# Moving RMSNorm statistics, gate columns and convolution stages in a conditioned decoder block on eight cores

## The chip, the cores and the metric

The kernel runs on the eight cores of one Trainium2 chip. The batch has 4 sequences of 8192 tokens; each core owns one half of one sequence, 4096 tokens. No core talks to another. The metric is device time in microseconds of the slowest core. Every core has TensorE (matmuls and transposes into eight PSUM banks), VectorE, ScalarE, GpSimd, and SyncE, which here only issues DMAs. In the profile they are called PE, DVE, ACT, POOL and SP.

## The reference, cut to what matters

Each token has 1024 channels. The block is computed as follows, with all sums over channels unless said otherwise:

```python
h = rms_norm(x, norm_mix_g) * (1 + sc1) + sh1
glu_in, qk_in, v, o_pre, if_pre, merge_pre = split(h @ w_in + b_in)
a = glu_in[..., :1024] * sigmoid(glu_in[..., 1024:])
a = silu(layer_norm(causal_depthwise_conv(a, 31 taps)))     # over channels
y_conv = a @ w_conv_pw + b_conv_pw
q, k = split(silu(causal_depthwise_conv(qk_in, 4 taps)))
hm = mlstm_chunkwise(q, k / 16, v, i_gate, f_gate)          # 4 heads of 256, running state
y_mlstm = sigmoid(o_pre) * (normalised hm per head * mlstm_norm_g)
y = (sigmoid(m1) * y_conv + sigmoid(m2) * y_mlstm) @ w_out
x = x + g1 * y
h = rms_norm(x, norm_ffn_g) * (1 + sc2) + sh2
x = x + g2 * ((silu(h @ w_gate) * (h @ w_up)) @ w_down)
out = rms_norm(x, final_norm_g)
```

`rms_norm` divides a token by the root of the mean of its squared channels. The mLSTM carries a 256 x 256 state per head along the sequence, so its chunks come one after the other.

## The kernel before, in words

A core works through tiles of 512 tokens: first eight tiles of the first half of its sequence (the prologue, which only builds up the mLSTM state and, in its last tile, the convolution's halo), then eight main tiles that give the output. In a tile j counts four groups of 128 tokens, which are also the chunks of the mLSTM; cc counts eight groups of 128 channels.

Engine code is recorded operation by operation and emitted in the order of recording. Each engine runs its own list in that order. Dependencies come from keys that name tiles, such as `("x", xb, j)` or `("big", i)`: a reader waits for the last writer, and a writer for the last writer and its readers. So every instruction in the profile stands at line 156 (a DMA at 153, a wait of a queue at 138), and groups are told apart by the names of their tiles. Nothing reorders the lists: the text of the program is the schedule. DMAs other than the prologue's weight preparation are all issued by SyncE, in program order, and a DMA whose buffer is not free holds up those behind it.

A main tile runs as follows:
- `qk_part` for the queries, then `glu_part`, which fills `aT`.
- `final_norm` of the tile before (statistics on ScalarE, scaling by VectorE in place in `xt`, a 2 MB store), and `load_x` of the next tile's x into the same buffer.
- `gates_B`: nine small TensorE products bring the gate values into columns, and VectorE copies them into `gcol` and `iob`.
- `mlstm_all(True)`. For each chunk: `ml_A(j + 1)` (key transposes, scores), `ml_B(j)` (the chunk's outputs and the state's update), `ml_Cpre(j)` (statistics of the heads on VectorE, a square root and the scaling into `hmtok` on ScalarE) and `ml_Ctr(j - 1)` (TensorE transposes `hmtok`, VectorE copies it to `hmT`). Between these stand the convolution stages. `conv_stage(cc)` does 31 taps as matmuls with diagonal matrices that SyncE loads into `dgbuf`, writes the result into `big`, and adds to two PSUM sums for the LayerNorm. Two stages go with each chunk: one ahead of `ml_Cpre(j)`, one behind it. `conv_finish` comes after everything else: mean and inverse deviation, then for each of the eight channel groups a subtraction and a multiplication on VectorE and a Silu on ScalarE.
- `merge_part`: for each channel group three projections of `hT` and one of the normalized convolution (`bank<-big,wr`), with sigmoids on ScalarE (`tmpf<-bank,cols_sb`).
- `resid_proj("out")`: 64 matmuls into four banks for each half of the channels; VectorE adds them to `xt`.
- `front` of the next tile: `rmsnorm_T` (four squares with accumulated sums, a root, a reciprocal on VectorE, then per j a scaling into one of two `xsb` buffers, eight transposes, and eight evictions into `hT`), the keys' `qk_part`, `gates_part`, `v_part`.
- `rmsnorm_T` for the feed-forward part, `ffn_up`, `resid_proj("dn")`.

All statistics share `ssq` and `rstd`, and use `xsb[1]` as the place for the squares. The lists that ScalarE and VectorE run have the table load of ScalarE in them too: it stands where the kind of function changes.

Of the kernel before, what the change touches and what calls it, by code (L numbers as in the profile page):

```python
# [9 lines left out]
BF16 = mybir.dt.bfloat16  # L10
AF = mybir.ActivationFunctionType
ALU = mybir.AluOpType
AX = mybir.AxisListType

D = 1024
# [3 lines left out]
EPS = 1e-6  # L19
# [160 lines left out]
def build(NS, NP):  # L180
# [26 lines left out]
    S = Sched(NDS)  # L207

    with ExitStack() as es:
        def sb(name, shape, dt=F32):  # L210
            return es.enter_context(nc.sbuf_tensor(name, shape, dt))
# [35 lines left out]
        Gf = sb("Gf", [128, D])  # L247
# [8 lines left out]
        xts = [sb(f"xt{i}", [128, 4, D]) for i in range(2)]  # L256
        xsb = [sb(f"xsb{i}", [128, D], BF16) for i in range(2)]
        junk = xsb[1]
        ptmp = sb("ptmp", [128, T])
        ssq = sb("ssq", [128, 4])  # L260
        rstd = sb("rstd", [128, 4])
        dg = [sb(f"dg{i}", [128, 128]) for i in range(4)]
        hT = sb("hT", [128, 8, T], BF16)
        aT = sb("aT", [128, 8, T + 30], BF16)
# [179 lines left out]
        def wload(src, keys, r0, nr, c0, ncol):  # L444
# [4 lines left out]
            S.dma("sp", lambda e: e.dma_start(out=v, in_=src[r0:r0 + nr * 128, c0:c0 + ncol].rearrange("(k p) n -> p k n", p=128)), r=keys, w=[sk])  # L449
            return v, sk  # L450

        def rmsnorm_T(Gc, shc_off, xb, dst=None):
            xt = xts[xb]
            if dst is None:
                dst, dkey = hT, (lambda fc: [("hT", fc)])
            else:
                dkey = lambda fc: [("hmT", j) for j in range(4)]
            mkey, gkey = ("modc1", "G1c") if shc_off == 0 else ("modc2", "G2c")
            for j in range(4):
                S.act(lambda e: e.activation(out=junk[:], in_=xt[:, j, :], func=AF.Square, accum_out=ssq[:, j:j + 1]), r=[("x", xb, j)], w=[("xs", 1), "ssq"])  # L460
            S.act(lambda e: e.activation(out=rstd[:], in_=ssq[:], func=AF.Sqrt, scale=1.0 / D, bias=EPS), r=["ssq"], w=["rstd"])
            S.dve(lambda e: e.reciprocal(out=rstd[:], in_=rstd[:]), r=["rstd"], w=["rstd"])
            bks = [nb(hold=True) for _ in range(4)]
            for j in range(4):
                xs, xsk = xsb[j % 2], ("xs", j % 2)
                S.act(lambda e: e.activation(out=xs[:], in_=xt[:, j, :], func=AF.Copy, scale=rstd[:, j:j + 1]), r=[("x", xb, j), "rstd"], w=[xsk])
                for fc in range(8):
                    b, bk = bks[fc // 2]
                    col = ((fc % 2) * 4 + j) * 128
                    S.pe(lambda e: e.transpose(out=b[:].bitcast(BF16)[:, col:col + 128], in_=xs[:, fc * 128:(fc + 1) * 128], identity=identb[:]), r=[xsk, "identb"], w=[bk])  # L470
            for fc in range(8):
                b, bk = bks[fc // 2]
                src = b[:].bitcast(BF16)[:, (fc % 2) * 512:(fc % 2 + 1) * 512]
                if (fc // 2) % 2 == 0:
                    S.act(lambda e: e.activation(out=dst[:, fc, :], in_=src, func=AF.Identity, scale=Gc[:, fc:fc + 1], bias=modc[:, shc_off + fc:shc_off + fc + 1]), r=[mkey, gkey], w=dkey(fc) + [bk])
                else:
                    S.dve(lambda e: e.tensor_scalar(out=dst[:, fc, :], in0=src, scalar1=Gc[:, fc:fc + 1], scalar2=modc[:, shc_off + fc:shc_off + fc + 1], op0=ALU.mult, op1=ALU.add), r=[mkey, gkey], w=dkey(fc) + [bk])
            rel(*[k for _, k in bks])
# [60 lines left out]
        def conv_stage(cc):  # L539
            (bs1, ks1), (bs2, ks2) = cvs["s1"], cvs["s2"]  # L540
            bc, bck = nb()
            for hf in range(2):
                taps = [hf * 16 + jl for jl in range(16 if hf == 0 else 15) if hf * 16 + jl >= NPOOL + NDVE]
                if not taps:
                    continue
                dg_, dgk = dgload(cc, hf)
                for j in taps:
                    jl = j - hf * 16
                    S.pe(lambda e: e.matmul(bc[:], lhsT=dg_[:, jl * 128:(jl + 1) * 128], rhs=aT[:, cc, j:j + T], start=(j == NPOOL + NDVE), stop=(j == 30)), r=[dgk, ("aT", cc)], w=[bck])
            yc = big[:, cc * 512:(cc + 1) * 512]  # L550
            yk = [("big", 2 * cc), ("big", 2 * cc + 1)]
            sq, sqk = tmp()
            S.act(lambda e: e.activation(out=yc, in_=bc[:], func=AF.Identity, bias=C("convb", cc), scale=1.0), r=["cols"], w=yk + [bck])
            S.act(lambda e: e.activation(out=sq[:], in_=bc[:], func=AF.Square, bias=C("convb", cc), scale=1.0), r=["cols"], w=[sqk, bck])
            S.pe(lambda e: e.matmul(bs1[:], lhsT=onesf[:], rhs=yc, start=(cc == 0), stop=(cc == 7)), r=yk + ["onesf"], w=[ks1])
            S.pe(lambda e: e.matmul(bs2[:], lhsT=onesf[:], rhs=sq[:], start=(cc == 0), stop=(cc == 7)), r=[sqk, "onesf"], w=[ks2])
            S.pool(lambda e: e.tensor_copy(out=aT[:, cc, 0:30], in_=aT[:, cc, T:T + 30]), r=[("aT", cc)], w=[("aT", cc)])
# [91 lines left out]
        def gates_B():  # L649
            bt, btk = nb()  # L650
            for j in range(4):
                S.pe(lambda e, j=j: e.transpose(out=bt[:, j * 8:j * 8 + 4], in_=g_w[:, j * 128:(j + 1) * 128], identity=ident[0:4, 0:4]), r=["g_i", "ident"], w=[btk])
                S.pe(lambda e, j=j: e.transpose(out=bt[:, j * 8 + 4:j * 8 + 8], in_=g_d[:, j * 128:(j + 1) * 128], identity=ident[0:4, 0:4]), r=["g_nb", "ident"], w=[btk])
            S.pe(lambda e: e.matmul(bt[:, 32:48], lhsT=ones1[0:4, :], rhs=g_iod[:], start=True, stop=True), r=["ones1", "g_iod"], w=[btk])
            S.dve(lambda e: e.tensor_copy(out=gcol[:], in_=bt[:, 0:32]), w=["gcol", btk])
            S.dve(lambda e: e.tensor_copy(out=iob[:], in_=bt[:, 32:48]), w=["iob", btk])
# [118 lines left out]
        def mlstm_all(full, kb=8, vsrc=None, vkeyf=None):  # L775
            ctxs = [None] * 4
            if full:
                conv_begin()
            ctxs[0] = ml_A(0, full, kb)
            for j in range(4):  # L780
                if j < 3:
                    ctxs[j + 1] = ml_A(j + 1, full, kb)
                ml_B(ctxs[j], full, vsrc, vkeyf)
                if full:
                    conv_stage(2 * j)
                    ml_Cpre(ctxs[j])
                    conv_stage(2 * j + 1)
                    if j > 0:
                        ml_Ctr(ctxs[j - 1])
            if full:  # L790
                ml_Ctr(ctxs[3])
                conv_finish()

        def merge_part():
            hmT_all = [("hmT", j) for j in range(4)]
# [61 lines left out]

        def final_norm(st, xb):
            xt = xts[xb]
            for j in range(4):  # L860
                S.act(lambda e: e.activation(out=junk[:], in_=xt[:, j, :], func=AF.Square, accum_out=ssq[:, j:j + 1]), r=[("x", xb, j)], w=[("xs", 1), "ssq"])
            S.act(lambda e: e.activation(out=rstd[:], in_=ssq[:], func=AF.Sqrt, scale=1.0 / D, bias=EPS), r=["ssq"], w=["rstd"])
            S.dve(lambda e: e.reciprocal(out=rstd[:], in_=rstd[:]), r=["rstd"], w=["rstd"])
            for j in range(4):
                S.dve(lambda e: e.scalar_tensor_tensor(out=xt[:, j, :], in0=xt[:, j, :], scalar=rstd[:, j:j + 1], in1=Gf[:], op0=ALU.mult, op1=ALU.mult), r=[("x", xb, j), "rstd", "Gf"], w=[("x", xb, j)])
            S.dma("sp", lambda e: e.dma_start(out=out_d[st * T:(st + 1) * T, :].rearrange("(j p) d -> p j d", p=128), in_=xt[:]), r=[("x", xb, j) for j in range(4)], out=True)

        def load_x(src, st, xb):
# [49 lines left out]
        def front(xb):  # L918
            rmsnorm_T(G1c, 0, xb)
            qk_part(list(range(8, 16)))  # L920
            gates_part()
            v_part()

        front(xi % 2)
        pending_final = None
        for st in range(NS):
            xb = xi % 2
            nxt = st + 1 < NS
            qk_part(list(range(0, 8)))
            glu_part(True)  # L930
            if pending_final is not None:
                final_norm(*pending_final)
                pending_final = None
            if nxt:
                load_x(xm, st + 1, (xi + 1) % 2)
            gates_B()
            mlstm_all(True)
            merge_part()
            resid_proj("out", xb)
            if nxt:  # L940
                front((xi + 1) % 2)
            rmsnorm_T(G2c, 16, xb, dst=hmT)
            ffn_up()
            resid_proj("dn", xb)
            pending_final = (st, xb)
            xi += 1
# [84 lines left out]
```

How the kernel before makes its waits and increments, by code:

```python
        def run_engine(ename, eng):  # L131
            waited = {}
            def wait(sem_key, sem, val):
                if waited.get(sem_key, 0) >= val:
                    return
                waited[sem_key] = val
                eng.wait_ge(sem, val)
            for op in ops:
                if op.eng != ename:
                    continue
                for d in sorted(op.deps):
                    dop = ops[d]
                    if dop.dma:
                        wait(dop.dsem, dsems[dop.dsem], dop.dval)
                    else:
                        wait(dop.eng, sems[dop.eng], dop.cnt)
                if op.dma:
                    if op.dprev > 0:
                        wait(op.dsem, dsems[op.dsem], op.dprev)
                    name, a, k = op.fn
                    getattr(eng, name)(*a, **k).then_inc(dsems[op.dsem], 16)
                else:
                    name, a, k = op.fn
                    ins = getattr(eng, name)(*a, **k)
                    if op.sig:
                        ins.then_inc(sems[ename], 1)
            if ename == "sp":
                for k, v in out_waits.items():
                    wait(k, dsems[k], v)
```

## Time and profile before

| what | us |
|---|---|
| median of three runs | 5225.34 |
| lowest and highest of them | 4832.0, 5380.37 |
| the profiled execution | 4832.0 |
| its span on the slowest core | 4830.4 |
| TensorE busy | 3711.0 (77%) |
| ScalarE busy | 1602.5 (33%) |
| VectorE busy | 1388.5 (29%) |

The profile is of one execution, the lowest of the three, and shows its slowest core; the cores are within 0.6% of each other. A line of a timeline gives start and duration in microseconds from the span's start, engine, operation, `out<-in` by the program's names without buffer numbers, shape and count, and in square brackets how long the engine had stood idle before it and for what. TensorE's clock has two levels, and the granted clock (PEclk) of a stretch says how much of it ran at which: 1.00 is 2.4 GHz throughout, 0.50 is 1.2 GHz.

### The profile page before, as it was taken

How to read it: one execution, taken by the hardware profiler on the slowest of the kernel's cores; microseconds unless marked ns; L12 is line 12 of the kernel's file. 1: busy time of each engine (PE TensorE's matmuls, PEld its weight loads, DVE VectorE, ACT ScalarE, POOL GpSimd, SP SyncE). 2: the span in 40 equal slices, each digit the busy share in tenths (PEclk: the TensorE clock that was granted, in tenths of full speed). 3: DMA queues.
4: the chain of work that ended last, by engine and by line, in shares of the span. 5: the costliest groups of instructions: out<-in, count | busy, mean ns of one | idle time of the engine just before them, and what ended most of it. 6: DMA issues, size and time to landing. Idle time of an engine off the chain costs nothing.

```text
span 4830.4 us, 69606 instructions; the slowest of 8 cores (4802.1 to 4830.4 us)
## 1 busy us (share of the span) xinstructions
PE 3711.0 (77%) x19072; PEld 1810.0 (37%) x19072; DVE 1388.5 (29%) x3325; ACT 1602.5 (33%) x2798; POOL 208.3 (4%) x334
## 2 busy tenths in 40 slices
PE   1555655768888878877897779787978797889778
PEld 1333333334434334433443334333433343344333
DVE  2123333332332233124212421242134113411341
ACT  1233533434342234233413341334133423332331
POOL 1111211300000000000000000000000000000000
PEclk9777777778999899989898989898989898989989
DMA  9966676534343424343444334433534352434334
GB/s 161 146 118 136 147 139 143 152 101 114 88 114 99 142 88 123 109 135 92 114 116 125 105 96 138 120 105 91 147 103 127 85 147 97 114 105 127 112 98 127
DMA packets 717422, 573.14 MB, mean 119 GB/s; under 512 B 21488, under 2 KB 660592, under 8 KB 716400
## 3 DMA queue, kind: packets, MB, share of 16 engines
q1 hardware_dynamic: 676944, 502.07, 36.8%
q0 software_dynamic: 40096, 66.61, 9.4%
q8 instruction: 161, 2.64, 0.2%
q14 instruction: 221, 1.81, 0.1%
HBM read 576.49 MB, written 65.55 MB: 133 GB/s over the span
## 4 chain that ended last, share of the span: by engine, by line
PE 68%; DVE 11%; DMA 8%; ACT 8%; issue 4%; DVEq 1%; another core or an unknown queue 0%; ACTq 0%; SPq 0%; POOL 0%; POOLq 0%
PE bank L156 68%; ACT xsb L156 3%; DMA wr<-s_in 2%; DMA wr<-w_ada 2%; DVE big L156 2%; DVE dgbuf L156 1%; DMA dgbuf<-s_dg 1%; DVE Cst L156 1%; ACT big L156 1%; DMA out<-xt 1%; DVE xt L156 1%; ACT L156 1%; DVE g_lf L156 1%; ACT hT L156 1%; DMA s_in<-w_in 1%
## 5 line engine op out<-in xcount | busy, mean ns | idle before, releaser
L156 PE MATMUL bank<-hT,wr 128*128 128x512 bf16 x4288 | 1018.2, 393 | 144.1 <-DMA wr<-s_in 86.7
L156 PEld LDWEIGHTS bank<-hT,wr 128*128 128x128 bf16 x4288 | 428.8, 101 | 694.4 <-issue 227.9
L156 PE MATMUL bank<-hmT,wr 128*128 128x512 bf16 x2816 | 623.2, 385 | 45.7 <-DVE hmT L156 45.7
L156 PE MATMUL bank<-aT,dgbuf 128*128 128x512 bf16 x1984 | 454.2, 387 | 56.0 <-DMA dgbuf<-s_dg 47.6
L156 PEld LDWEIGHTS bank<-hmT,wr 128*128 128x128 bf16 x2816 | 278.2, 99 | 388.8 <-issue 66.9
L156 ACT ACTIVATE tmpf<-bank,cols_sb 128x512 f32<-128x512 f32 x328 | 223.7, 687 | 444.3 <-PE bank L156 437.9
L156 ACT ACTIVATE qkb<-bank,cols_sb 128x512 bf16<-128x512 f32 x200 | 137.9, 690 | 543.3 <-PE bank L156 541.0
L156 PEld LDWEIGHTS bank<-aT,dgbuf 128*128 128x128 bf16 x1984 | 193.8, 99 | 312.6 <-issue 99.9
L156 PE MATMUL bank<-wr,hT 128*128 128x256 bf16 x2048 | 306.4, 299 | 0.0
L156 PE MATMUL bank<-wr,big 128*128 128x512 bf16 x1408 | 305.2, 379 | 0.0
L156 DVE TENSOR_TENSOR big<-bank,tmpf 128x512 bf16<-128x512 f32 x176 | 121.8, 692 | 510.4 <-PE bank L156 493.6
L156 ACT ACTIVATE tmpf<-bank 128x512 f32<-128x512 f32 x176 | 105.1, 597 | 471.2 <-PE bank L156 471.1
L156 PE MATMUL bank<-qkb,dqbuf 128*128 128x512 bf16 x800 | 211.8, 388 | 59.6 <-DMA dqbuf<-s_dq 50.4
L156 ACT ACTIVATE big<-bank,cols_sb 128x512 f32<-128x512 f32 x64 | 44.0, 687 | 552.7 <-PE bank L156 552.7
L156 PEld LDWEIGHTS bank<-wr,hT 128*128 128x128 bf16 x2048 | 195.0, 105 | 68.6 <-issue 11.8
L156 PE MATMUL bank<-big,wr 128*128 128x512 bf16 x512 | 134.4, 410 | 101.2 <-ACT big L156 101.2
L156 DVE TENSOR_TENSOR_SCAN g_nb<-g_one,g_lf 4x128 f32<-4x128 f32 x64 | 26.4, 413 | 636.8 <-ACT g_lf L156 631.8
L156 DVE SCALAR_TENSOR_TENSOR Cst<-Cst,iob,bank 128x512 f32<-128x512 f32 x256 | 175.3, 742 | 113.8 <-PE bank L156 113.8
L156 PE MATMUL bank<-identb,xsb 128*128 128x128 bf16 x768 | 96.0, 303 | 139.3 <-ACT xsb L156 137.9
L156 PEld LDWEIGHTS bank<-wr,big 128*128 128x128 bf16 x1408 | 137.7, 98 | 166.2
L156 ACT ACT_TABLE_LOAD x101 | 129.6, 1283 | 156.2 <-PE bank L156 110.0
L156 DVE TENSOR_TENSOR xt<-bank,xt 128x512 f32<-128x512 f32 x128 | 79.5, 684 | 345.8 <-PE bank L156 345.8
(154 smaller groups left out, 3760.8 us busy)
## 6 DMA issues: line engine op xcount, KB each, us to landing
wr<-s_in SPq DMA_DIRECT2D x332, 512.0 KB, 6.7
wr<-s_up SPq DMA_DIRECT2D x176, 512.0 KB, 4.4
dgbuf<-s_dg SPq DMA_DIRECT2D x128, 512.0 KB, 3.3
wr<-s_dn SPq DMA_DIRECT2D x176, 256.0 KB, 2.7
dqbuf<-s_dq SPq DMA_DIRECT2D x100, 256.0 KB, 5.2
xt<-xp SPq DMA_DIRECT2D x8, 2048.0 KB, 9.6
xt<-xm SPq DMA_DIRECT2D x8, 2048.0 KB, 8.9
wr<-s_pw SPq DMA_DIRECT2D x32, 512.0 KB, 4.1
```

Of the source, the lines that this page charges most:

```text
L156: ins = getattr(eng, name)(*a, **k)
```

## The change

The statistics become a function of their own, `rms_stats(xb, si)`, with three sets of `ssq` and `rstd` and their own buffer `sqj` for the squares. Those of the next tile's first norm are called right behind `mlstm_all(True)`, ahead of `merge_part`; `rmsnorm_T` then finds them done. The feed-forward norm and the final norm compute theirs where they did. `gates_B` moves to the end of `front`. The convolution stages are dealt to the chunks as 2, 3, 3, 0, and `conv_finish` moves from the end to ahead of `ml_Cpre(3)`.

```diff
+        def rms_stats(xb, si):
+            xt = xts[xb]
+            ssq_, sk_ = ssqs[si], ("ssq", si)
+            rstd_, rk_ = rstds[si], ("rstd", si)
+            for j in range(4):
+                S.act(lambda e: e.activation(out=sqj[:], in_=xt[:, j, :], func=AF.Square, accum_out=ssq_[:, j:j + 1]), r=[("x", xb, j)], w=["sqj", sk_])
+            S.act(lambda e: e.activation(out=rstd_[:], in_=ssq_[:], func=AF.Sqrt, scale=1.0 / D, bias=EPS), r=[sk_], w=[rk_])
+            S.dve(lambda e: e.reciprocal(out=rstd_[:], in_=rstd_[:]), r=[rk_], w=[rk_])
+            if si == 0:
+                stats_done[xb] = True
...
         def rmsnorm_T(Gc, shc_off, xb, dst=None):
-            for j in range(4):
-                S.act(lambda e: e.activation(out=junk[:], in_=xt[:, j, :], func=AF.Square, accum_out=ssq[:, j:j + 1]), r=[("x", xb, j)], w=[("xs", 1), "ssq"])
-            S.act(lambda e: e.activation(out=rstd[:], in_=ssq[:], func=AF.Sqrt, scale=1.0 / D, bias=EPS), r=["ssq"], w=["rstd"])
-            S.dve(lambda e: e.reciprocal(out=rstd[:], in_=rstd[:]), r=["rstd"], w=["rstd"])
+            si = 0 if shc_off == 0 else 1
+            rstd, rk = rstds[si], ("rstd", si)
+            if not (si == 0 and stats_done.get(xb)):
+                rms_stats(xb, si)
+            stats_done[xb] = False
...
                 ml_B(ctxs[j], full, vsrc, vkeyf)
                 if full:
-                    conv_stage(2 * j)
+                    for cc in ([0, 1], [2, 3, 4], [5, 6, 7], [])[j][:1]:
+                        conv_stage(cc)
+                    if j == 3:
+                        conv_finish()
                     ml_Cpre(ctxs[j])
-                    conv_stage(2 * j + 1)
+                    for cc in ([0, 1], [2, 3, 4], [5, 6, 7], [])[j][1:]:
+                        conv_stage(cc)
                     if j > 0:
                         ml_Ctr(ctxs[j - 1])
             if full:
                 ml_Ctr(ctxs[3])
-                conv_finish()
...
         def front(xb):
             v_part()
+            gates_B()
...
-            gates_B()
             mlstm_all(True)
+            if nxt:
+                rms_stats((xi + 1) % 2, 0)
             merge_part()
```

`final_norm` calls `rms_stats(xb, 2)` in the same place as its own statistics stood.

How the lists change is seen best at two places. The first is VectorE at the end of `mlstm_all(True)` of a main tile, before: the last of `ml_B(3)`, then `ml_Cpre(3)`, then the first of `conv_finish` (`tmpf<-mean_sb`).

```order
L156 SCALAR_TENSOR_TENSOR nst<-nst,iob,bank 128x2 x4
L156 BN_STATS st<-bank 128x6 x4
L156 BN_AGGR mv<-st 128x2 x4
L156 TENSOR_SCALAR sm<-sm 128x4
L156 TENSOR_TENSOR sm<-sm 128x4
L156 TENSOR_TENSOR sm<-sm,gcol 128x4
L156 TENSOR_TENSOR sm<-sm 128x4
L156 SCALAR_TENSOR_TENSOR sm<-sm,mv 128x4
L156 RECIPROCAL sm<-sm 128x4
L156 SCALAR_TENSOR_TENSOR sm<-mv,sm 128x4
L156 COPY hmT<-bank 128x8x128 x2
L156 SCALAR_TENSOR_TENSOR tmpf<-mean_sb 128x512
```

And in the changed kernel, from the last pair of `conv_finish` on; in front of these rows stand its other work and the four `nst`:

```order
L156 TENSOR_TENSOR big<-big,mean_sb 128x512
L156 TENSOR_TENSOR big<-big,rstd_sb 128x512
L156 BN_STATS st<-bank 128x6 x4
L156 BN_AGGR mv<-st 128x2 x4
L156 TENSOR_SCALAR sm<-sm 128x4
L156 TENSOR_TENSOR sm<-sm 128x4
L156 TENSOR_TENSOR sm<-sm,gcol 128x4
L156 TENSOR_TENSOR sm<-sm 128x4
L156 SCALAR_TENSOR_TENSOR sm<-sm,mv 128x4
L156 RECIPROCAL sm<-sm 128x4
L156 SCALAR_TENSOR_TENSOR sm<-mv,sm 128x4
L156 COPY hmT<-bank 128x8x128 x2
```

`ml_Cpre(3)` has moved behind the 19 operations of `conv_finish`, and the copies of both last `hmT` parts with it. On TensorE the transposes of `hmtok` for chunks 2 and 3 stand ahead of the merge's projections in both kernels.

The second place is ScalarE from the end of the recurrence to the next tile's norm, before (`sqj` and `xsb,ssq` are squares, `tmpf<-bank,cols_sb x24` the merge's sigmoids):

```order
L156 ACTIVATE big<-big,cols_sb 128x512 x8
L156 ACTIVATE tmpf<-bank,cols_sb 128x512 x24
L156 ACTIVATE xsb,ssq<-xt 128x1024 x4
L156 ACTIVATE rstd<-ssq 128x4
L156 ACTIVATE xsb<-xt,rstd 128x1024 x4
L156 ACTIVATE hT<-bank,modc,G1c 128x512 x4
```

And in the changed kernel:

```order
L156 ACTIVATE big<-big,cols_sb 128x512 x8
L156 ACTIVATE sm<-sm 128x4
L156 ACTIVATE hmtok<-bank,sm 128x256 x4
L156 ACTIVATE sqj,ssq<-xt 128x1024 x4
L156 ACTIVATE rstd<-ssq 128x4
L156 ACTIVATE tmpf<-bank,cols_sb 128x512 x24
L156 ACTIVATE xsb<-xt,rstd 128x1024 x4
L156 ACTIVATE hT<-bank,modc,G1c 128x512 x4
```

Chunk 3's root and `hmtok` now follow the Silus, and the next tile's squares and root have gone from behind the sigmoids to ahead of them.

## Rows read from the trace of the kernel before

**Rows 1.** The page's first line, whole program.

```profile
span 4830.4 us, 69606 instructions; the slowest of 8 cores (4802.1 to 4830.4 us)
```

**Rows 2.** Waits of TensorE, whole span: who for what, total us, times, longest.

```profile
PE bank L156 <- ACT big L156: 161.0, 72, 13.0
PE bank L156 <- ACT xsb L156: 137.9, 50, 8.5
```

**Rows 3.** Timeline of TensorE, sixth main tile, from `ml_B(3)` to the merge.

```profile
3636.21 0.27 PE L156 MATMUL bank<-vtok,tmpf 128*128 128x256 bf16 x1
...
3641.38 0.16 PE L156 MATMUL bank<-onesb,ktok 128*128 128x1 bf16 x1
...
3661.08 1.06 PE L156 MATMUL bank<-identb,hmtok 128*128 128x128 bf16 x16
...
3664.74 3.61 PE L156 MATMUL bank<-hT,wr 128*128 128x512 bf16 x16 [0.87 <-DVE tmpf L156]
3680.96 3.57 PE L156 MATMUL bank<-big,wr 128*128 128x512 bf16 x8 [12.61 <-ACT big L156]
```

**Rows 4.** Timeline of VectorE, same stretch.

```profile
3643.15 1.18 DVE L156 SCALAR_TENSOR_TENSOR nst<-nst,iob,bank 128x2 f32<-128x2 f32 x4
...
3648.38 0.17 DVE L156 SCALAR_TENSOR_TENSOR sm<-sm,mv 128x4 f32<-128x4 f32 x1
...
3663.01 0.68 DVE L156 SCALAR_TENSOR_TENSOR tmpf<-mean_sb 128x512 f32<-128x512 f32 x1
...
3679.11 0.69 DVE L156 TENSOR_TENSOR big<-big,rstd_sb 128x512 f32<-128x512 f32 x1
```

**Rows 5.** Timeline of ScalarE, same stretch.

```profile
3650.24 0.20 ACT L156 ACTIVATE sm<-sm 128x4 f32<-128x4 f32 x1
3651.08 2.54 ACT L156 ACTIVATE hmtok<-bank,sm 128x256 bf16<-128x256 f32 x4 [0.65 <-DVE sm L156]
...
3679.90 0.81 ACT L156 ACTIVATE big<-big,cols_sb 128x512 bf16<-128x512 f32 x1 [0.59 <-DVE big L156]
3680.73 1.28 ACT L156 ACT_TABLE_LOAD   x1
3682.02 1.84 ACT L156 ACTIVATE tmpf<-bank,cols_sb 128x512 f32<-128x512 f32 x3
```

**Rows 6.** Windows: stretch, length, busy PE, PEld, DVE, ACT, POOL, granted clock, DMA.

```profile
3681.00:3685.00 4.00, 4.00 (x10) 1.39 (x11) 1.50 (x3) 2.85 (x4) 0.00 (x0) 0.50 0.00 0
```

**Rows 7.** Timeline of TensorE, next tile's norm; last row the feed-forward norm.

```profile
3733.25 13.98 PE L156 MATMUL bank<-wr,qkT 128*128 128x512 bf16 x64
3750.64 2.05 PE L156 MATMUL bank<-identb,xsb 128*128 128x128 bf16 x16 [3.42 <-ACT xsb L156]
...
3758.20 6.46 PE L156 MATMUL bank<-hT,wr 128*128 128x512 bf16 x16 [3.11 <-ACT hT L156]
...
3821.86 2.05 PE L156 MATMUL bank<-identb,xsb 128*128 128x128 bf16 x16 [8.48 <-ACT xsb L156]
```

**Rows 8.** Timeline of VectorE: next tile's norm, and the start of the recurrence.

```profile
3739.78 2.48 DVE L156 TENSOR_TENSOR xt<-bank,xt 128x512 f32<-128x512 f32 x4 [4.71 <-PE bank L156]
...
3749.08 0.17 DVE L156 RECIPROCAL rstd<-rstd 128x4 f32<-128x4 f32 x1
...
4009.10 0.18 DVE L156 COPY gcol<-bank 128x32 f32<-128x32 f32 x1
```

**Rows 9.** Timeline of ScalarE, next tile's norm.

```profile
3732.37 1.05 ACT L156 ACTIVATE xsb<-xt 128x1024 bf16<-128x1024 f32 x1
...
3738.59 0.21 ACT L156 ACTIVATE rstd<-ssq 128x4 f32<-128x4 f32 x1
3749.35 2.19 ACT L156 ACTIVATE xsb<-xt,rstd 128x1024 bf16<-128x1024 f32 x2 [10.55 <-DVE rstd L156]
...
3754.55 3.19 ACT L156 ACTIVATE hT<-bank,modc,G1c 128x512 bf16<-128x512 bf16 x4 [0.61 <-PE bank L156]
```

**Rows 10.** The chain of waits behind the sixth tile's final norm: start, us, what.

```profile
4009.26 7.95 DMA out<-xt
...
4017.70 8.52 DMA dgbuf<-s_dg
```

More of the change, by code:

```diff
@@ L259, in build @@
         ptmp = sb("ptmp", [128, T])
-        ssq = sb("ssq", [128, 4])
-        rstd = sb("rstd", [128, 4])
+        ssqs = [sb(f"ssq{i}", [128, 4]) for i in range(3)]
+        rstds = [sb(f"rstd{i}", [128, 4]) for i in range(3)]
+        sqj = sb("sqj", [128, D], BF16)
         dg = [sb(f"dg{i}", [128, 128]) for i in range(4)]
@@ L450, in wload @@
             return v, sk
+        stats_done = {}
+        def rms_stats(xb, si):
[8 more added lines that the diff above has]
+                stats_done[xb] = True
         def rmsnorm_T(Gc, shc_off, xb, dst=None):
@@ L465, in rmsnorm_T @@
                 xs, xsk = xsb[j % 2], ("xs", j % 2)
-                S.act(lambda e: e.activation(out=xs[:], in_=xt[:, j, :], func=AF.Copy, scale=rstd[:, j:j + 1]), r=[("x", xb, j), "rstd"], w=[xsk])
+                S.act(lambda e: e.activation(out=xs[:], in_=xt[:, j, :], func=AF.Copy, scale=rstd[:, j:j + 1]), r=[("x", xb, j), rk], w=[xsk])
                 for fc in range(8):
@@ L859, in final_norm @@
             xt = xts[xb]
+            rms_stats(xb, 2)
+            rstd = rstds[2]
             for j in range(4):
[L861 to L865, printed above, removed]
+                S.dve(lambda e: e.scalar_tensor_tensor(out=xt[:, j, :], in0=xt[:, j, :], scalar=rstd[:, j:j + 1], in1=Gf[:], op0=ALU.mult, op1=ALU.mult), r=[("x", xb, j), ("rstd", 2), "Gf"], w=[("x", xb, j)])
             S.dma("sp", lambda e: e.dma_start(out=out_d[st * T:(st + 1) * T, :].rearrange("(j p) d -> p j d", p=128), in_=xt[:]), r=[("x", xb, j) for j in range(4)], out=True)
```

## The prediction

> **What bounds the kernel now.** I read the page first, then the list of waits, then the timelines of one main tile (the sixth of eight, 3.6 to 4.0 ms), and last the chain of waits around that tile's recurrence. The span is 4830.4 us [rows 1] inside a profiled execution of 4832.0. TensorE is the engine that everything else feeds, so the reader should look for the places where it stands idle and ask what ends each. The largest such sum in the waits is on ScalarE's `big` (161.0 us), the next on ScalarE's `xsb` (137.9 us) [rows 2]. Both recur once per tile, and the change touches both.
>
> The first is at the end of the convolution's LayerNorm. In [rows 3] TensorE finishes the last transposes at 3662, runs the first projections of the merge, and then stands for 12.61 us (0.87 before that) until the eight normalized channels are there: 13.5 us a tile. VectorE spends that time on `conv_finish`, from 3663.01 to 3679.80, 16.8 us [rows 4]. The second is the norm of the next tile: TensorE ends the output projection at 3747.23, and starts the next tile's projections at 3758.20, 11.0 us later [rows 7].
>
> **The change, part by part.**
>
> *The tail of the recurrence, each of 8 tiles.* The eight convolution stages now stand as 2, 3, 3 and 0 over the four chunks, and `conv_finish` stands ahead of `ml_Cpre(3)`. The stages are the same work; what moves is the cover. Before, the chunk-3 statistics (`ml_Cpre(3)`) ran on VectorE and ScalarE while TensorE had the last convolution stage, and the `hmtok` tile was ready at 3653.6 [rows 5], 7 us before TensorE came to transpose it. Now nothing follows `ml_B(3)` on TensorE but the two `ml_Ctr`, and the second waits for `ml_Cpre(3)`, which on VectorE is queued behind all of `conv_finish`. The first order piece shows it. The merge's projections, which need nothing from it, stand behind those transposes on TensorE.
>
> I lay the chain out from the start of `ml_B(3)` (3636.21 in [rows 3]):
> - VectorE is through with `ml_B(3)` when `nst` ends at 3644.33 [rows 4]: +8.1.
> - `conv_finish` on VectorE, with its wait for ScalarE's square root: 16.8 [rows 4], so +24.9.
> - The ten small operations of `ml_Cpre`, 3644.33 to 3648.55 [rows 4]: 4.2, so +29.1.
> - On ScalarE the root now comes after eight Silus, and so behind a table load, 1.28 [rows 5]; from the root to the end of `hmtok` 3650.24 to 3653.62, 3.4 [rows 5]. So +33.8, and TensorE's second transposes start at +33.9.
>
> TensorE itself is done with `ml_B(3)` at 3641.54 [rows 3], +5.3, and with the eight transposes of chunk 2 (16 take 1.06 in [rows 3]) at +5.8. It stands for 28.1 us, where it stood for 13.5. The normalized channels are then long ready, so the wait on `big` is gone, not added. Difference +14.6 us a tile, 8 tiles: **+117 us**. After the old wait TensorE ran at a granted clock of 0.50 [rows 6], the lower of its two levels (1.2 GHz), and 8 matmuls took 3.57 us [rows 3] where 64 take 13.98 at full clock [rows 7], so 1.8 lost. I take the same loss after the longer wait, that is 0. The bounds are 0 and another 8 slow matmuls, 1.8 x 8 = 14 us.
>
> The table load is a place where the Trainium skill speaks against the change. Before the merge's sigmoids the load at 3680.73 lasts 1.28, and the first sigmoid starts at 3682.02 [rows 5]. "ScalarE: Activation LUTs", section What ACT_TABLE_LOAD costs, adds a drain of about 1.38 us to each switch of set. By that rule the tail would be 8 x 1.38 = 11 us longer, an estimate of 4931. The row decides here: the last Silu ends at 3680.71, the load stands at 3680.73 and the sigmoid follows it [rows 5], with no room for a drain.
>
> *The next tile's statistics, 7 tiles.* The four squares and the root go from behind the merge to ahead of its sigmoids (second order piece). Despite the change's name they lie behind the recurrence on ScalarE, not beside it. Removed: VectorE's reciprocal was ready to run when the root ended at 3738.80 [rows 9], but it is queued behind the residual additions and ran at 3749.08 [rows 8]; so the first scaled `xsb` began at 3749.35 [rows 9], and TensorE's transposes at 3750.64 [rows 7]. Now the reciprocal is done during the merge, and both `xsb` buffers are filled during the output projection. TensorE transposes chunks 0 and 1 right at 3747.2. Chunk 2's scaling can start when chunk 0's transposes leave its buffer, 3747.8, and two scalings take 2.19 [rows 9], so chunk 3 is scaled by 3750.05 and the `hT` evictions begin near 3750.6 in place of 3754.55 [rows 9]. Gain 4.0 us, 7 tiles: **-28 us**. Two things bound it. The restart after it ran slowly, 16 matmuls in 6.46 [rows 7] against 3.5 at full clock; if the shorter pause keeps the clock up, 3.0 x 7 = 21 us more come back. If the pause does not shrink, the gain is 0. I take the gain without the clock, since TensorE is still idle for most of 7 us, and the 16 transposes after only 3.42 us of wait took 2.05 us [rows 7] against 1.06 [rows 3].
>
> "TensorE: Matmul & The Clock Gate", section Part 4: PE-mode transpose, says that transposes do not raise the clock. By it the 8 transposes ahead of the merge would run at the low level and help nothing, some 0.5 us a tile more, an estimate of 4924 for the whole.
>
> The price of the moved squares is on ScalarE ahead of the merge's first sigmoid: from 3732.37 to the root's 3738.80 [rows 9], less the table load of 1.28, 5.2 us. TensorE has up to 8 banks, two channels' worth (some 14 us), to run ahead, and used 3 of them before its old wait. I cost it at nothing; without that cover it would be 5.2 x 7 = 36 us.
>
> *The gate columns* (`gates_B`) move from ahead of the recurrence to behind `v_part`. On TensorE they are nine small products in front of a wait of 8.48 us [rows 7], and free. At the old place their two copies on VectorE stood behind the final norm, at 4009.10 [rows 8], so ScalarE's `ktok` and `Cbf` start earlier and `ml_B(0)` ends a microsecond or two sooner. That gains nothing: the first convolution stage waits for SyncE's queue, which runs output store 7.95, issue of the load of x, then the diagonal matrices 8.52 us, landed at 4026.2 [rows 10]. That chain hangs on the final norm's VectorE work, which does not move. What is late next is that DMA, so 0 for seven tiles; the first tile has no final norm and gains about 1 us.
>
> *The separate buffers* (`sqj`, `ssqs`, `rstds`) take waits away where ScalarE alone read and wrote in order: 0. The second norm's statistics stay where they were, with the 8.48 us.
>
> **Sum**: 4832 + 117 - 28 - 1 = **4920 us**, 1.8% above. This is against the profiled execution. The median of the three runs shown, 5225, lies 8% above that execution and the highest 11%, for reasons that the profile of one execution doesn't hold; the sum is for executions like the profiled one, and I forecast nothing about the others.
>
> **The rivals.**
> 1. *Slower by over 2%: the front does not give back.* Place: between output projection and next projections. If `xsb` of chunks 2 and 3, or the banks, hold the transposes as long as the reciprocal did, the 28 us stay lost: 4832 + 117 = 4949 (+2.4%). It decides once less than 2.7 us of the 4.0 a tile are had. For it: two buffers serve four chunks, and the banks of the second half are in VectorE's additions until the reciprocal at 3749.08 [rows 8]. Against it: the four banks that it takes are those of the first half, whose additions end at 3742.26 [rows 8].
> 2. *The merge starves.* The squares delay the first sigmoid and TensorE runs out of banks: up to 4920 + 36 = 4956. Against it: the 14 us of room.
> 3. *The tail does not grow.* If VectorE's work on `conv_finish` were done when `ml_B(3)` ends, the transposes would wait no longer than the projections did: 4832 - 28 - 1 = 4803 (-0.6%). The statistics' sums are complete before `ml_B(3)`, which speaks for it, but VectorE's order has `ml_B(3)` first.
> 4. *The change does what its placing aims at*, and `conv_finish` hides altogether: 4832 - 8 x 13.5 - 28 = 4696 (-2.8%). There is no TensorE work left behind the eighth stage but `ml_B(3)`, 5.3 us against a chain of 34.
>
> **How the numbers follow.** Forecast 0.62, rivals 0.14, 0.09, 0.10, 0.03, and 0.02 for none of these. The forecast's own range is 4899 (clock kept up in the front) to 4940 (the 14 us of slow restarts and a few more). A change of 2%, about what a measurement of this kernel can tell from none, is 97 us, or 4929, which cuts this range; I give 0.19 of its 0.62 to the upper side. Slower 0.19 + 0.14 + 0.09 = 0.42, faster 0.03 + 0.01 = 0.04, within 2% the remaining 0.54. The range takes the forecast and the first two rivals with a margin: 4880 to 4965; rivals 3 and 4 are outside.
>
> **What would show it.** In the profile after: TensorE's wait on `big` (161.0) falls to some 60, the 0.93 us of each stage; a new wait on `hmtok` of some 28 us stands 8 times, with `conv_finish` ahead of BN_STATS on VectorE. The 3.42 before the `xsb` transposes goes, and `hT` begins some 4 us sooner after the output projection. The wait on `dgbuf` ahead of the first stage stays. Wrong would be a wait on `hmtok` under 20 us, a fresh wait inside the merge, or a front pause that still measures 11 us.

## The result and the profile after

The changed kernel takes 4917.19 us, the median of 11 runs. Against the kernel before, its ratio is 1.0167, with a 95% interval of 1.014 to 1.0194: slower, by an amount well clear of noise, though under 2%. The median of the kernel before over all its runs, 5069 us, is no measure for this, since many of them fell in a slower state of the chip; all ratios, times and tiles below are of runs and cores outside that state, and where only one such run exists its ratio stands without an interval.

Two lines of the page of the changed kernel:

```profile
span 4914.5 us, 69673 instructions; the slowest of 8 cores (4884.2 to 4914.5 us)
...
PE 3690.6 (75%) x19072; PEld 1804.9 (37%) x19072; DVE 1390.7 (28%) x3325; ACT 1602.5 (33%) x2799; POOL 209.3 (4%) x334
```

The operations are the same. The span is 84 us longer than before (4830.4) and TensorE is busy 20 us less (3711.0 before), so it stands idle for 104 us more. TensorE's waits after, answering to [rows 2]:

```profile
PE bank L156 <- ACT hmtok L156: 222.2, 8, 28.1
...
PE bank L156 <- ACT xsb L156: 115.2, 48, 8.4
...
PE bank L156 <- DMA dgbuf<-s_dg: 60.0, 7, 11.4
PE bank L156 <- ACT big L156: 59.5, 64, 0.9
```

The wait on `big` has lost its eight long members, as forecast to "some 60". In their place stands a wait on `hmtok`, 8 times, 27.8 us each. The timeline of TensorE after, sixth main tile, from `ml_B(3)` to the merge, answers to [rows 3]:

```profile
3711.30 0.27 PE L156 MATMUL bank<-vtok,tmpf 128*128 128x256 bf16 x1
...
3716.89 0.21 PE L156 MATMUL bank<-onesb,ktok 128*128 128x1 bf16 x1
3717.14 1.01 PE L156 MATMUL bank<-identb,hmtok 128*128 128x128 bf16 x8
3745.48 1.01 PE L156 MATMUL bank<-identb,hmtok 128*128 128x128 bf16 x8 [27.32 <-ACT hmtok L156]
3746.28 6.63 PE L156 MATMUL bank<-hT,wr 128*128 128x512 bf16 x24
3752.75 1.89 PE L156 MATMUL bank<-big,wr 128*128 128x512 bf16 x8
```

From the start of `ml_B(3)` to the second transposes are 34.2 us; the prediction had 33.9. VectorE in the same stretch, answering to [rows 4]:

```profile
3718.49 1.18 DVE L156 SCALAR_TENSOR_TENSOR nst<-nst,iob,bank 128x2 f32<-128x2 f32 x4
3719.58 0.68 DVE L156 SCALAR_TENSOR_TENSOR tmpf<-mean_sb 128x512 f32<-128x512 f32 x1
...
3735.67 0.69 DVE L156 TENSOR_TENSOR big<-big,rstd_sb 128x512 f32<-128x512 f32 x1
3736.28 2.03 DVE L156 BATCH_NORM_STATS2 st<-bank 128x6 f32<-128x256 f32 x4
...
3740.41 0.16 DVE L156 SCALAR_TENSOR_TENSOR sm<-sm,mv 128x4 f32<-128x4 f32 x1
```

This is one unbroken chain: `ml_B(3)`, 16.8 us of `conv_finish`, then 4.2 us of `ml_Cpre(3)`. ScalarE follows it, answering to [rows 5]:

```profile
3736.46 0.81 ACT L156 ACTIVATE big<-big,cols_sb 128x512 bf16<-128x512 f32 x1 [0.59 <-DVE big L156]
3740.65 1.28 ACT L156 ACT_TABLE_LOAD   x1 [3.38 <-DVE sm L156]
3741.95 0.20 ACT L156 ACTIVATE sm<-sm 128x4 f32<-128x4 f32 x1
3742.79 2.54 ACT L156 ACTIVATE hmtok<-bank,sm 128x256 bf16<-128x256 f32 x4 [0.64 <-DVE sm L156]
3745.23 1.04 ACT L156 ACTIVATE sqj<-xt 128x1024 bf16<-128x1024 f32 x1
...
3750.18 0.20 ACT L156 ACTIVATE rstd<-ssq 128x4 f32<-128x4 f32 x1
3750.97 1.28 ACT L156 ACT_TABLE_LOAD   x1 [0.58 <-PE bank L156]
3752.26 1.85 ACT L156 ACTIVATE tmpf<-bank,cols_sb 128x512 f32<-128x512 f32 x3
```

The root waits 1.28 us for its table and then starts; no drain is added. The squares hold back the merge's sigmoids until 3752.26, and TensorE doesn't notice: its `bank<-big,wr` follows the 24 projections at once.

The front of the next tile, TensorE after, answering to [rows 7]:

```profile
3816.64 1.06 PE L156 MATMUL bank<-identb,xsb 128*128 128x128 bf16 x16
3818.64 0.61 PE L156 MATMUL bank<-identb,xsb 128*128 128x128 bf16 x8 [0.94 <-ACT xsb L156]
3819.68 0.61 PE L156 MATMUL bank<-identb,xsb 128*128 128x128 bf16 x8 [0.43 <-ACT xsb L156]
3823.87 5.33 PE L156 MATMUL bank<-hT,wr 128*128 128x512 bf16 x16 [3.59 <-ACT hT L156]
```

and ScalarE, answering to [rows 9]:

```profile
3801.94 2.17 ACT L156 ACTIVATE xsb<-xt,rstd 128x1024 bf16<-128x1024 f32 x2
3817.34 2.19 ACT L156 ACTIVATE xsb<-xt,rstd 128x1024 bf16<-128x1024 f32 x2 [13.23 <-PE bank L156]
3820.05 3.19 ACT L156 ACTIVATE hT<-bank,modc,G1c 128x512 bf16<-128x512 bf16 x4 [0.52 <-PE bank L156]
```

Both `xsb` are filled at 3804.11, 12.5 us before TensorE comes for them. The transposes follow the output projection without a pause, and the next projections start 7.1 us after its end (3816.80), where they took 11.0. In five other tiles it is 6.9. The clock gained too. These windows are 18 us from the end of the output projection, of before and then of the changed kernel (stretch, length, busy PE, PEld, DVE, ACT, POOL, granted clock, DMA):

```profile
3747.00:3765.00 18.00, 11.07 (x53) 5.61 (x52) 4.33 (x9) 8.52 (x11) 0.00 (x0) 0.62 0.00 0
```

```profile
3816.60:3834.60 18.00, 13.03 (x75) 6.34 (x74) 4.23 (x8) 10.85 (x18) 0.00 (x0) 0.81 0.03 4
```

The same windows of six tiles have 0.62 to 0.81 before and 0.81 to 0.91 after. Much of that shows in the transposes. The 16 projections behind them took 4.94 to 6.50 us before (mean 5.95) and 5.30 to 5.92 after (mean 5.61).

### The profile page after: what moved, and what is told of

The parts are those of the page before. It is cut to its first block, busy times and chain, and to the rows that moved or that the text cites. A ratio compares the mean times of both kernels' runs of the same rounds, so it can differ in the third digit from the quotient of the medians.

```text
span 4914.5 us, 69673 instructions; the slowest of 8 cores (4884.2 to 4914.5 us)
## 1 busy us (share of the span) xinstructions
PE 3690.6 (75%) x19072; PEld 1804.9 (37%) x19072; DVE 1390.7 (28%) x3325; ACT 1602.5 (33%) x2799; POOL 209.3 (4%) x334
## 4 chain that ended last, share of the span: by engine, by line
PE 66%; DVE 11%; DMA 9%; ACT 8%; issue 5%; DVEq 1%; another core or an unknown queue 0%; ACTq 0%; SPq 0%; POOL 0%; POOLq 0%
PE bank L156 66%; DMA wr<-s_in 3%; DMA wr<-w_ada 2%; DVE big L156 2%; DVE dgbuf L156 1%; DMA dgbuf<-s_dg 1%; ACT sqj L156 1%; DVE Cst L156 1%; DMA out<-xt 1%; ACT xsb L156 1%; ACT big L156 1%; DVE g_lf L156 1%; ACT hT L156 1%; ACT L156 1%; DMA dqbuf<-s_dq 1%
## 5 line engine op out<-in xcount | busy, mean ns | idle before, releaser
L156 PE MATMUL bank<-identb,hmtok 128*128 128x128 bf16 x256 | 23.9, 249 | 223.6 <-ACT hmtok L156 222.2
L156 ACT ACTIVATE xsb<-xt,rstd 128x1024 bf16<-128x1024 f32 x96 | 104.9, 1140 | 222.5 <-DVE rstd L156 126.2
```

Of the source, the lines that this page charges most:

```text
L156: ins = getattr(eng, name)(*a, **k)
```

## The experiments

The prologue, whose order of operations no kernel here changes, is uneven: in the profile of before, the eight cores reach the first convolution stage of the first main tile between 1210.3 and 1230.5 us. The slowest core of before is there at 1222.8, that of after at 1233.5, and those of the first two experiments that follow at 1232.1 and 1211.7. So beside the ratio I read each kernel's tile, which is free of it: the time from the first final norm's scaling on VectorE to the seventh, by six. Single cores differ in this too. In the profile of before, the slowest core has the longest tile of the eight, 1.7 us over their mean. So the last column, the mean over the cores of the profile, is the one to compare; it is over eight cores, and over four for the statistics behind the merge (cores 4 to 7) and for the gate columns (cores 0 to 3).

```
                        slowest core                    mean of the cores
kernel                  first     seventh   us a tile   us a tile
before                  1663.14   4471.95   468.1       466.39
after                   1685.02   4545.24   476.7       475.94
tail only               1686.87   4574.36   481.2       480.51
no tail                 1649.72   4421.22   461.9       461.15
deal only               1683.96   4547.32   477.2       477.19
statistics late                                         461.35
gate columns only                                       467.71
merge ahead             1684.20   4448.74   460.8       461.04
final norm early        1657.24   4299.16   440.3       440.39
all three               1649.11   4250.01   433.5       432.77
all, statistics late    1645.91   4226.36   430.1       430.07
```

**The tail alone.** The kernel before, with this part of the change only:

```diff
-                    conv_stage(2 * j)
+                    for cc in ([0, 1], [2, 3, 4], [5, 6, 7], [])[j][:1]:
+                        conv_stage(cc)
+                    if j == 3:
+                        conv_finish()
                     ml_Cpre(ctxs[j])
-                    conv_stage(2 * j + 1)
+                    for cc in ([0, 1], [2, 3, 4], [5, 6, 7], [])[j][1:]:
+                        conv_stage(cc)
...
-                conv_finish()
```

> The kernel before with only the convolution stages dealt 2, 3, 3, 0 and conv_finish ahead of ml_Cpre(3). Theory (the slowdown is the recurrence's tail alone): a wait of TensorE on hmtok near 27.8 us in each of 8 tiles where 13.5 us on big stood, some 112 us in all, ratio 1.023 (1.020 to 1.026). Rival (the moved squares or gate columns carry part of the cost, and the tail costs less than the trace suggests): ratio below 1.015.

One run, 4947.8 us, beside 4844 to 4856 of before: 1.020, the lower end of what was expected. The tile takes 14.1 us more, and the waits hold the new member that was expected:

```profile
PE bank L156 <- ACT hmtok L156: 223.2, 8, 28.1
```

The theory holds; the rival is out.

**Everything but the tail.** The changed kernel with the stages and `conv_finish` as before (the diff above, reversed).

> The changed kernel with the convolution stages and conv_finish where they were before: only hoisted statistics, gate columns and separate buffers remain. Theory: the pause ahead of the next tile's projections shrinks from 11.0 to 7.2 us and its restart is 1.1 us quicker, 7 x 4.9 = 34 us gained, ratio 0.993 (0.990 to 0.996). Rival (the squares ahead of the sigmoids cost the merge what the front gains): ratio 1.000 or above, with a wait inside the merge.

Ratio 0.9899 (0.9829 to 0.9968), 5.2 us a tile less. Faster, as the theory has it; the ratio is just below the range that was given, and the tile near the 4.9 us read off one tile. The list of waits has none inside the merge, so the rival is out. Tail and rest together give 14.1 - 5.2 = 8.9 us a tile where the whole change has 9.6; what the missing 0.7 is, no run shows.

**Only the deal of the stages.** As the first, but `conv_finish` left at the end.

```diff
-                    if j == 3:
-                        conv_finish()
...
             if full:
                 ml_Ctr(ctxs[3])
+                conv_finish()
```

> The kernel before with the stages dealt 2, 3, 3, 0, but conv_finish left at the end. It tells the missing cover of ml_Cpre(3) from the queueing behind conv_finish. If queueing behind conv_finish is the whole cost: hmtok is ready early, the wait stays near 13.5 us a tile, ratio 1.000. If it is the cover: ml_Cpre(3), the copies of hmT and conv_finish stand one after the other on VectorE behind ml_B(3); the second transposes wait some 10 us and the product with big some 13 more, 9 us a tile over before, ratio 1.015 (1.011 to 1.019).

Ratio 1.0179, too uncertain by itself (0.9961 to 1.0398), but 10.8 us a tile more than before, and TensorE's timeline shows how:

```profile
3726.98 1.01 PE L156 MATMUL bank<-identb,hmtok 128*128 128x128 bf16 x8 [9.77 <-ACT hmtok L156]
3727.79 6.52 PE L156 MATMUL bank<-hT,wr 128*128 128x512 bf16 x24
...
3746.66 3.57 PE L156 MATMUL bank<-big,wr 128*128 128x512 bf16 x8 [12.35 <-ACT big L156]
```

Two waits, 22.1 us, where 13.5 stood, and behind the first of them a second slow restart (24 projections in 6.52 us, against 5.34 at full speed). So of the 14.1 us of the tail some eleven come from taking the last stages away from behind `ml_B(3)`, and some three from the place of `conv_finish` once they are gone. Moving `conv_finish` alone, with the stages left where they were, was not run. My prediction laid the stress on the queueing behind `conv_finish`; that was the smaller share.

**The statistics behind the merge.** The kernel without the tail, with the next tile's statistics called later:

```diff
             mlstm_all(True)
-            if nxt:
-                rms_stats((xi + 1) % 2, 0)
             merge_part()
+            if nxt:
+                rms_stats((xi + 1) % 2, 0)
```

> As the kernel with the tail undone, but the next tile's statistics are called behind merge_part, ahead of the output projection: ScalarE's order is then that of before, and only the reciprocal goes ahead of the residual additions on VectorE. Theory (the front's pause was the reciprocal's place in VectorE's queue): the whole gain comes, ratio 0.993, the same as without this move within 0.002. Rival (the squares have to be early): ratio 1.000.

One run, 4816.8 us, 0.993 of the 4849 that before has beside it. The tile is within 0.2 us of that without this move, and the waits on `xsb` sum to 116.2 us on core 7, beside 115.1. What gained was getting VectorE's reciprocal out from behind the residual additions; that the squares come early has no share in it.

**The gate columns alone.** The kernel before with `gates_B()` moved from ahead of `mlstm_all(True)` to behind `v_part()`.

> The kernel before with only gates_B moved behind v_part. Theory: free at the new place and worth nothing at the old one, because the first convolution stage waits for the diagonal matrices behind SyncE's output store: ratio 1.000 (0.998 to 1.002), the first 31 taps of a tile still start some 17 us after the final norm's last scaling. Rival (the columns were on the path, and with them part of what the kernel without the tail gained): 1.5 to 3 us a tile, ratio 0.995 to 0.997.

One run, 4857.8 us against 4846: 1.002, and the tile is no shorter (467.7 us, where the same four cores of before have 466.8). On core 1, the first 31 taps of the seventh tile start 4047.44 - 4029.04 = 18.4 us after the store of the output began; before it was 4026.36 - 4009.26 = 17.1. The last row is from the profile of before.

```profile
4030.73 0.37 PE L156 MATMUL bank<-vtok,tmpf 128*128 128x256 bf16 x1 [12.37 <-DVE tmpf L156]
4033.85 0.19 PE L156 MATMUL bank<-nbf,qkT 128*128 128x1 bf16 x2 [2.32 <-DVE nbf L156]
4047.44 8.29 PE L156 MATMUL bank<-aT,dgbuf 128*128 128x512 bf16 x31 [9.15 <-DMA dgbuf<-s_dg]
```

```profile
4026.36 8.76 PE L156 MATMUL bank<-aT,dgbuf 128*128 128x512 bf16 x31 [6.77 <-DMA dgbuf<-s_dg]
```

TensorE is ready for the taps 9.3 us after the store began, where it was 10.3, and that microsecond is waited for again at the diagonal matrices. Nothing is gained, as predicted.

**The merge's projections ahead.** From here on the runs look for a better kernel. This one is the kernel without the tail, with the second channel group's three gate projections ahead of the first product with `big` (and seven `tmpf`, in the room of two unused tiles):

```diff
+            gates_of(0)
+            gates_of(1)
+            merge_of(0)
+            merge_of(1)
+            for cc in range(2, 8):
+                gates_of(cc)
+                merge_of(cc)
```

Here `gates_of` holds the projections of `wo`, `wm`, `wc` with their sigmoids, and `merge_of` that of `wp` with what follows.

> The changed kernel with the tail undone, and with the three gate projections of the merge's second channel group ahead of the first product with the normalized convolution (six banks and seven temporaries in use). Theory (TensorE has work that needs nothing from conv_finish, it only stands behind it in the list): the wait of 12.6 us on big falls by 5.2 us a tile to some 7.4, 41 us in all, ratio 0.982 (0.978 to 0.986). Rival (ScalarE's sigmoids behind the Silus hold the banks, and the wait returns inside the merge): ratio 0.990, as without it.

Ratio 0.9906 (0.9877 to 0.9935): the rival. TensorE and ScalarE at the restart:

```profile
3671.92 5.90 PE L156 MATMUL bank<-big,wr 128*128 128x512 bf16 x16 [7.78 <-ACT big L156]
3680.64 6.50 PE L156 MATMUL bank<-hT,wr 128*128 128x512 bf16 x23 [2.82 <-ACT tmpf L156]
```

```profile
3671.57 1.04 ACT L156 ACTIVATE sqj<-xt 128x1024 bf16<-128x1024 f32 x1
...
3677.80 0.21 ACT L156 ACTIVATE rstd<-ssq 128x4 f32<-128x4 f32 x1
3678.02 1.28 ACT L156 ACT_TABLE_LOAD   x1
3679.32 3.58 ACT L156 ACTIVATE tmpf<-bank,cols_sb 128x512 f32<-128x512 f32 x6
```

The wait on `big` did fall by 5 us. But six banks now wait for the sigmoids, and ScalarE first does the hoisted squares and loads two tables, 7.7 us. That is the starved merge of the prediction's second rival, at the place that it named; with three banks in use it did not occur, with six it does. The wait of 2.8 us and another slow restart take it back: the tile gained 0.1 us of 5.2. (The slowest cores alone say 1.1.) The same profile holds the counter-test, for the last tile has no next one and so no squares there. Its restart has no second wait:

```profile
4583.38 5.85 PE L156 MATMUL bank<-big,wr 128*128 128x512 bf16 x16 [7.43 <-ACT big L156]
4589.28 5.13 PE L156 MATMUL bank<-hT,wr 128*128 128x512 bf16 x23
```

From its seventh to its eighth final norm this kernel takes 337.2 us, and the kernel without the tail 342.9. There the whole gain is had.

**The final norm earlier.** The kernel without the tail, with the final norm computed ahead of `glu_part`:

```diff
             qk_part(list(range(0, 8)))
-            glu_part(True)
             if pending_final is not None:
                 final_norm(*pending_final)
+            glu_part(True)
+            if pending_final is not None:
+                store_x(*pending_final)
                 pending_final = None
...
```

`store_x` is the store that stood at the end of `final_norm`.

> The changed kernel with the tail undone, and with the final norm of the tile before computed ahead of glu_part; its store and the load of x are issued behind glu_part. Theory (the start of the recurrence hangs on the final norm, the store and then the diagonal matrices, 12.4 + 2.3 + 8.8 us of waits on TensorE): most of these go, 16 to 20 us in 7 tiles, ratio 0.963 to 0.968. Rival (the squares among the sigmoids of glu_part stall TensorE, or the diagonal matrices still come late): ratio above 0.980.

One run, 4673.0 us, 0.964 of before's 4846, as expected. The tile is 20.8 us shorter. TensorE's wait of 12.4 us ahead of the first `tmpf` is down to this, and the wait on `dgbuf` is gone from the list:

```profile
3883.58 0.27 PE L156 MATMUL bank<-vtok,tmpf 128*128 128x256 bf16 x1 [1.97 <-DVE tmpf L156]
```

How much of the gain is the norm itself and how much the store and the loads behind it, no run separates.

**All three.** Both of these, and the feed-forward norm's statistics called in the middle of `v_part`.

> Both of these together, and the statistics of the feed-forward norm called in the middle of v_part, where ScalarE has room: TensorE's wait of 8.2 us ahead of that norm's transposes should fall to some 2 in 7 tiles, 0.9%. If the three gains add up: ratio 0.946 (0.940 to 0.955). If they take the same slack: above 0.960.

Two runs, 4615 and 4621 us, 0.953, which is the upper part of the range expected, and 7.6 us a tile under the one before. The waits on `xsb` fell from 115 to 70.4 us, 6.4 a tile; the merge's part is still held up (7 waits on `tmpf`, 16.1 us).

**All three, the statistics behind the merge.** The same with the move of the fourth experiment.

> The kernel with all three gains, but the next tile's statistics called behind merge_part in place of ahead of it. In the run with only the merge's projections moved forward, the wait on big fell by 5.2 us a tile and the tile by only 1.1: the six banks were held while ScalarE did the four squares and two table loads (7.7 us) ahead of the sigmoids, and TensorE waited 2.8 us inside the merge. Theory (the squares took the gain back): without them there that wait goes and the tile gets 3 to 5 us shorter, 24 to 40 us in all against the kernel with all three, ratio 0.945 to 0.949 where that one stands near 0.953. Rival (the banks are the limit whatever ScalarE does): no difference, ratio 0.953.

Ratio **0.9453** (0.9416 to 0.9490), median of all its seven runs 4591.2 us: the fastest here. The wait on `tmpf` inside the merge is gone, as the theory has it, and the tile is 2.7 us shorter. That is 7 x 2.7 = 19 us, somewhat under the 24 to 40 that were expected.

## Why the prediction was right, and where not

**What failed is the step from the sum to the verdict.** The prediction said that 2% is about what a measurement of this kernel can tell from no change, and therefore gave "within 2%" the largest chance, 0.54, to a sum of +1.8%. No row stands behind that 2%. The interval of this comparison is 0.27% to each side, so the measured loss of 1.67% is a clear one. The forecast's own range, 4899 to 4940, and both slower rivals, 0.85 of the chance in all, lay on the slower side by more than that interval. The mechanism and the sum said "slower"; the coarse threshold turned this into "no change".

**The sum** itself came out: 4920 forecast, 4917 measured (4916.1 in the profiled execution), and the ratio 1.0167 against 1.018. That it did so to 3 us is luck. The forecast put all its 88 us into the main tiles. Over the eight cores of the two profiles, the mean times give 79 us there: 10.1 up to the first final norm, 6 x 9.6 between the first and the seventh, 11.1 from there to the eighth. Another 5.8 us are prologue, which no step of the change explains, which is well inside the 20 us by which cores differ there, and which I did not forecast. The terms:
- *Tail*, +14.6 us a tile: the wait measured 27.8 (28.1 forecast), the tile with the tail alone +14.1. The restart, which I took as equal, was about that. Before, the 32 matmuls behind the wait lost 2.2 to 2.9 us against full speed in the eight tiles (mean 2.5). After, the 24 behind the transposes lost 1.2 to 2.3 (mean 1.8), and the eight transposes another 0.4 (1.01 us, against 0.61). The Trainium skill ("TensorE: Matmul & The Clock Gate", Part 4: PE-mode transpose) says that transposes do not raise the clock. The rows lean against it, since the matmuls behind eight transposes lost less than those without, but the ranges touch and the waits ahead of them differ (27.8 and 12.6 us), so they do not settle it.
- *Front*, -4.0 us a tile: 4.0 in the pause (10.97 to 6.9 or 7.1), and some 0.3 in the restart, which I had left in the range and not in the sum. The sixth tile alone shows 1.1 there (5.33 against 6.46 us), but the six tiles do not. The kernel without the tail, with restarts of 5.1 to 5.3 us in five of six tiles, measured -5.2 a tile.
- *Gate columns* and *separate buffers*, 0: confirmed for the former by its own run. The latter were never run alone.
- *Squares ahead of the sigmoids*, 0: confirmed in the changed kernel, and the condition under which it fails was met by the run with six banks.
- *Table load*, 1.28 us and no drain: confirmed, against the drain that the Trainium skill ("ScalarE: Activation LUTs", What ACT_TABLE_LOAD costs) adds. Where two switches follow each other at once, in the run with six banks, the root ends at 3678.01, the load stands at 3678.02 and the sigmoid at 3679.32.

## What to carry to other kernels

A serial chain on VectorE and ScalarE is covered only by TensorE work that stands behind its start in the list: moving two matmul stages ahead of the recurrence's last step cost 11 us a tile with all operations unchanged. Ask of a hoist what it is queued ahead of, and how many banks are held while it runs; the same squares were free behind three open banks and cost 3 to 5 us a tile behind six. The largest gain lay where the chain of waits ran through a norm, a store and the loads queued behind it, and starting that chain 28 us of TensorE work earlier was worth 20.8 us a tile. And before a percentage is called too small to measure, look for the row that says so.

## What was not expected

The low clock after a longer wait cost no more than after a short one. In the sixth tile 27.3 us of idling lost TensorE 1.3 us of matmul time, and 12.6 us lost 2.3 (3.57 us in [rows 3], and the row below). Over eight tiles the means are 1.8 and 2.5.

```profile
3684.33 5.92 PE L156 MATMUL bank<-hT,wr 128*128 128x512 bf16 x24
```

A pause broken up by work (16 transposes at once, then 8 and 8) kept more of the clock than one with a 3.4 us hole at its start: a granted clock of 0.81 against 0.62 over the same 18 us, and 0.81 to 0.91 against 0.62 to 0.81 over six tiles. The projections behind it did not all profit; two of the six slow restarts of before, at 4.9 and 5.0 us, were quicker than any of after.
